# Holding back the first feed-forward weight loads until the first normalised half has returned from DRAM

## The diff under test

The load of the first FFN piece `('g',0,0)` also waits on the two transfers that bring the first half back into `BBC`. The `u`, `d` and `w_ada` pieces stand behind it in the same in-order queue and so come later too. The other loads, the compute instructions and their order are the same.

```diff
             self.plan = list(plan)
             self.pi = 0
+            self.gate = {}
...
                 else:
                     src = SCR[skey][0][:, :, :]
                     rd = [SCR[skey][1]]
+            rd = rd + self.gate.get(key, [])
             S.dma('pool', v, src, reads=rd, writes=[buf], sem='A%d' % k)
...
         finish_half(0)
+        AR.gate[('g', 0, 0)] = [b for _, b in BBC[0]]
         steps(c1, 4)
         for h in range(4):
             AR.release(('pw1', h))
```

## The program it belongs to

```
def conv_module(h, ctx, ...):
    a = h @ w_pw1 + b_pw1
    z = a[..., :D_MODEL] * sigmoid(a[..., D_MODEL:])
    full = concatenate([ctx, z], axis=1)
    y = depthwise_conv(full, w_dw) + b_dw             # 31 taps
    y = silu(layernorm(y, ln_g, ln_b))
    return y @ w_pw2 + b_pw2, full[:, -CONV_CTX:, :]
def swiglu(h, w_gate, w_up, w_down):
    return (silu(h @ w_gate) * (h @ w_up)) @ w_down
# each layer, with shift, scale and gate from the conditioning vector:
x = x + g1 * mixer(modulate(rmsnorm(x, norm_mix_g[i]), sh1, sc1))
x = x + g2 * swiglu(modulate(rmsnorm(x, norm_ffn_g[i]), sh2, sc2), ...)
```

## Where the time went without the edit

| what | value |
|---|---|
| time, median of 3 runs | 1973.54 us (1970.57 to 1976.2) |
| profiled execution: time | 1972.97 us |
| its span, core 0 (slowest) | 1971.4 us |
| spans of all cores | 1948.6 to 1971.4 us |
| TensorE busy | 1683.1 us, 85% |
| TensorE idle before the matmuls that read `BBC` | 21.1 us |
| VectorE, ScalarE busy | 985.4 us, 589.7 us |
| chain that ended last: TensorE, DMA, VectorE, ScalarE | 66%, 10%, 10%, 8% |

### One profiled run, no edit

The page is one execution under the profiler, slowest core; times in us unless marked ns, Lnnn a source line. Parts: engine busy times, 40 slices in busy tenths (PEclk is TensorE's granted clock), DMA queues, the critical chain, the costliest instruction groups (busy, mean ns, idle before and its releaser), DMA issues.

```text
span 1971.4 us, 27871 instructions; the slowest of 8 cores (1948.6 to 1971.4 us)
## 1 busy us (share of the span) xinstructions
PE 1683.1 (85%) x10184; PEld 816.5 (41%) x10184; DVE 985.4 (50%) x1615; ACT 589.7 (30%) x834; POOL 83.7 (4%) x112
## 2 busy tenths in 40 slices
PE   1487875959799999998888888987789999999986
PEld 0134533523344444443344443443334444444443
DVE  1346672683543446435555655564635433453457
ACT  1334562673511101113323342424442111111143
POOL 1000010000000000000000000000000000000000
PEclk8698987988899999999988999999989999999998
DMA  9964599015451315440337662347240302241013
GB/s 165 148 173 91 78 157 217 28 49 162 65 71 23 54 27 78 64 76 5 43 86 131 128 150 65 128 86 171 86 86 1 65 1 33 36 75 20 1 50 123
DMA packets 108202, 162.39 MB, mean 82 GB/s; under 512 B 3328, under 2 KB 82944, under 8 KB 103298
## 3 DMA queue, kind: packets, MB, share of 16 engines
q0 software_dynamic: 79696, 104.48, 31.7%
q1 hardware_dynamic: 28372, 56.12, 9.3%
HBM read 214.07 MB, written 27.72 MB: 123 GB/s over the span
## 4 chain that ended last, share of the span: by engine, by line
PE 66%; DMA 10%; DVE 10%; ACT 8%; issue 5%; DVEq 0%; ACTq 0%; POOL 0%; SPq 0%; POOLq 0%
PE PS L443 62%; PE PS L452 4%; DMA Wada<-w_ada 3%; DMA Wpw<-w_pw 2%; DMA scr_b<-BBR 1%; ACT L464 1%; DMA scr_z<-ZT 1%; ACT HF L464 1%; DVE X L480 1%; DVE gTM L480 1%; DVE ST L1429 1%; DVE gRS L486 1%; ACT HB L464 1%; DMA Wgo<-scr_wo 1%; DVE fRS L486 1%
## 5 line engine op out<-in xcount | busy, mean ns | idle before, releaser
L443 PE MATMUL PS<-HF,Wg 128*128 128x512 bf16 x1408 | 340.3, 385 | 32.4 <-ACT HF L464 31.4
L443 PE MATMUL PS<-HF,Wu 128*128 128x512 bf16 x1408 | 335.2, 381 | 0.0
L443 PE MATMUL PS<-HID,Wd 128*128 128x512 bf16 (+1 forms) x1440 | 319.5, 379 | 15.8 <-DVE HID L468 14.4
L468 DVE TENSOR_TENSOR HID<-SGT,PS 128x512 bf16<-128x512 f32 x176 | 120.7, 687 | 407.2 <-PE PS L443 381.9
L480 DVE SCALAR_TENSOR_TENSOR X<-PS,MOD,X 128x512 f32<-128x512 f32 (+1 forms) x392 | 262.7, 733 | 104.0 <-PE PS L443 103.9
L464 ACT ACTIVATE SGT<-PS 128x512 f32<-128x512 f32 x176 | 104.7, 596 | 693.1 <-PE PS L443 629.6
L443 PEld LDWEIGHTS PS<-HF,Wg 128*128 128x128 bf16 x1408 | 138.2, 99 | 201.0 <-issue 42.6
L443 PEld LDWEIGHTS PS<-HID,Wd 128*128 128x128 bf16 x1440 | 140.9, 99 | 183.5 <-issue 28.9
L443 PEld LDWEIGHTS PS<-HF,Wu 128*128 128x128 bf16 x1408 | 138.5, 98 | 169.5 <-issue 7.1
L443 PE MATMUL PS<-HB,Wpw 128*128 128x512 bf16 x512 | 122.6, 400 | 36.9 <-DMA Wpw<-w_pw 23.7
L443 PE MATMUL PS<-Wv,H 128*128 128x512 bf16 x512 | 125.1, 389 | 17.7 <-DVE MOD L468 11.5
(11 more groups left out here) (181 smaller groups left out, 1434.7 us busy)
## 6 DMA issues: line engine op xcount, KB each, us to landing
Wada<-w_ada POOLq DMA_DIRECT2D x24, 1024.0 KB, 12.1
Wgu<-scr_wu POOLq DMA_DIRECT2D x12, 1024.0 KB, 5.3
Wgo<-scr_wo POOLq DMA_DIRECT2D x12, 1024.0 KB, 5.2
X<-xp SPq DMA_DIRECT2D x10, 1024.0 KB, 20.1
Wg<-w_gate POOLq DMA_DIRECT2D x10, 1024.0 KB, 12.1
Wu<-w_up POOLq DMA_DIRECT2D x10, 1024.0 KB, 14.6
Wd<-w_down POOLq DMA_DIRECT2D x10, 1024.0 KB, 11.4
Wpw<-w_pw POOLq DMA_DIRECT2D x6, 1024.0 KB, 23.4
```

What stands on the lines that cost most here:

```text
L443: ins = pe.matmul(out, lhsT=l, rhs=r, start=(first and i == 0), stop=(last and i == n - 1))
L468: return S.comp('dve', lambda v, o=out, a=in0, b=in1, op=op: v.tensor_tensor(out=o, in0=a, in1=b, op=op), reads, writes)
```

## Measured

The edit saved 1.1% of the run time.

| what | before | after |
|---|---|---|
| time, median | 1974.45 us | 1953.23 us |
| ratio of the times, with its 95% interval | | 0.9894 (0.9874 to 0.9913) |
| profiled execution: time | 1972.97 us | 1953.39 us |
| its span, slowest core | 1971.4 us (core 0) | 1951.8 us (core 3) |
| spans, mean of the 8 cores | 1962.5 us | 1942.9 us |

The medians are 21.2 us apart (the median before, 1973.54 us ahead of the prediction, has a fourth run in it now).

The account below looks back on a forecast made before the run. The prediction took TensorE, where the change acts, to be bound by a DRAM round trip: 21 us of idle time closed less 3 us for the X reload gives 18 us, so 1955.5 us, range 1948 to 1969 us.

Parts of the forecast that it names:

- the string bounds TensorE, and two of its links are swollen: DRAM round trip on the SP queue: two links took 19.28 and 14.84 us against medians 6.1 and 3.7, excess 24.3 us.
- the whole idle stretch of TensorE before the matmuls that read `BBC` closes: TensorE from near 312 to 333.35 us: the whole idle stretch of 21.1 us closes if the 24.3 us excess goes.
- `BBC` would land near 309 us, before TensorE needs it at 312: End of the round trip: without the 24.3 us excess, BBC lands near 309 us, before TensorE needs it at 312.
- the moved loads, which now collide with the reload of `X`, cost 3 us: Behind BBC: weights run against the X reload, and a late piece stalls VectorE and TensorE; 3 us taken off.
- the forecast gain of 18 us: Whole kernel: 21 us of closed idle time less 3 us for the X reload, giving 1955.5 us.
- the moved weights come in time: First FFN weights: their first matmul, at 396.83 us before, would stand near 376, over 60 us after the gate opens.

## Review

### Why the prediction was right

**The main cause.** The kernel is 21.2 us faster (1974.45 to 1953.23 us) because four 1 MB weight loads no longer run beside the DRAM round trip of the first half. That round trip is a string of transfers on one in-order queue, where each readback is issued when its store has landed and the next store right behind it. In it, the store `scr_b` of the first part of the normalised half went from 19.28 to 7.23 us and the store `scr_z` behind it from 14.84 to 7.28 us, 19.6 us together, and TensorE ran out of other work before the string ended. It is the traffic and not the wait: with the wait kept and the same loads also issued at their old time, the ratio to the kernel before was 0.9992 (0.9949 to 1.0035) and `scr_b` took 18.50 us again; with no wait and the loads cut to a sixteenth, the string was quick and the first `BBC` matmul started at 310.4 us, against 309.3 with the change and 330.6 before.

**That the string bounds TensorE, and two of its links are swollen: right.** The prediction took the medians of the same transfers, 6.1 us for `scr_b` and 3.7 us for `scr_z`, as their length without the loads, which makes an excess of 24.3 us. Measured, the two gave back 19.6 us, since `scr_z` still took 7.28 us and not 3.7, and `scr_b` 7.23 us and not 6.1.

**That the whole idle stretch of TensorE before the matmuls that read `BBC` closes, 21.1 us: wrong in its parts.** That idle time fell from 20.0 to 5.2 us in the mean of the cores, by 14.8 us. Another wait, which the prediction did not have, gave 7.1 us more. The convolution matmuls of the second half wait for `ZR<-scr_z`, the readback that is issued right behind the first link of the same string, and their idle time fell from about 10.5 to about 3.4 us. On core 6, before and after (in total, times, longest):

```profile
PE PS L452 <- DMA ZR<-scr_z: 11.6, 1, 11.6
PE PS L454 <- DMA ZR<-scr_z: 4.2, 1, 4.2
```

From the issue of this readback to the matmul that it feeds passed 12.3 us before and 5.0 us after, in the mean. Against that, the waits for `U`, which VectorE makes for the convolution, grew from 1.0 to 3.3 us. The three come to 19.6 us, which fits the idle time of TensorE from 262 us to the `BBC` matmul, down from 31.5 to 12.3 us. The rest of the 21.3 us by which that matmul came earlier, 1.8 us, is idle time that was gone before 262 us, where the change does not act yet, and lies within the scatter of the traces there. So it is partly luck that the forecast's 21 us came so near: the wait that it counted closed by 14.8 of 20.0 us only, and one that it did not count made up for it.

On the slowest core the trace put the `ZR` wait, of 8.8 us, down to a ScalarE operation, `BBR`. Six of the other cores had `ZR<-scr_z` there, at 9.6 to 11.7 us, and on the slowest too the matmul started 12.3 us after the issue of the readback.

**That `BBC` would land near 309 us, before TensorE needs it at 312: wrong on both sides.** On the slowest core it landed at 311.4 us, since the excess was over-sized by 4.7 us while the string began 1.6 us earlier. And with the `ZR` wait shortened TensorE had run out of work at 306.4 us there (311.57 less 5.15 us of idle time), so 5 us of idle time stayed.

**That the moved loads, which now collide with the reload of `X`, cost 3 us: too much.** The `X` pieces did land later, 28.8 us after issue in place of 22.3 on the slowest core. But TensorE was busy for all 22 us of the stretch from 312 to 334 us, in which they landed, and the stage from the first `BBC` matmul to the first FFN matmul took 64.3 us with the change, 64.0 us before it, and 63.6 us with the loads cut to a sixteenth. The price is under 1 us. So the forecast gain of 18 us was short of the 21.2 us by about the 3 us that were taken off, and the 21 us it started from was the right size made of two waits, not one.

**That the moved weights come in time: right.** They were issued at 311.97 us, the gate piece landed 28.1 us later and the down piece 38.3 us after its issue, and the first reader started at 376.18 us, released by VectorE.

**What the time of the loads decides.** With the loads released by the first part of `BBC`, some 18 us earlier, the second `scr_b` and the last transfer into `BBC` took 28.9 us in place of 14.3, and the first `BBC` matmul was 15.1 us later than with the change; the ratio to the kernel before was 0.9969 (0.9928 to 1.001). With one load of four left in its old place the first `BBC` matmul was 4.3 us later, at a ratio of 0.9919 (0.9864 to 0.9974).

The Trainium skill, DMA: Bandwidth & Descriptors, in the section Rules for kernel authors, says that spreading transfers over issuing engines does not help since all "run on the same 16 DMA engines and interleave". The traces fit it: the string was issued by SyncE and the weights by GpSimd, and `scr_b` took 19.28 us beside the weights and 7.23 us without them.

What stays open: how much of the slowing is the core's own 16 DMA engines and how much is memory that several cores read at the same moment. All cores run the same program, and no run here separates the two.

### What to carry to other kernels

Where an engine idles behind a string of dependent transfers, compare each link with the same transfer in a quiet stretch; the excess, not the length of the string, is the most that moving other traffic can win there (24.3 us by the medians here, of which 19.6 came back). Bulk loads that are needed late belong after the last link, into a stretch in which the compute engines have work: released one part too early they took back 15.1 of 21.3 us here. Before you count a wait by the slowest core alone, look at what ended it on the other cores.

### What the runs showed of the hardware

The megabytes of the page's queue lines undercount the loads that convert from f32 to bf16 on the way. The lines of the kernel after, for the two main queues (packets, MB, share of the 16 engines' span) and for memory:

```profile
q0 software_dynamic: 79696, 104.48, 31.3%
q1 hardware_dynamic: 28372, 56.12, 9.3%
HBM read 214.07 MB, written 27.72 MB: 124 GB/s over the span
```

And of the kernel in which the four loads are also issued at their old time, and so twice:

```profile
q0 software_dynamic: 83344, 108.67, 32.4%
HBM read 222.46 MB, written 27.72 MB: 126 GB/s over the span
```

Four loads more are 4.19 MB by the queue's count and 8.39 MB by that of memory: the first counts the bf16 that arrives, the second the f32 that is read. By the queue's count the first queue costs 0.30% of the span for each MB and the second 0.17%, and the conversion looks dear. But 24 loads of the first queue, 25.2 MB, read bf16 that the kernel wrote itself; the other 79.3 MB were read as 158.6 MB. That makes 183.8 MB read and 0.17% for each, the same as on the second queue, an estimate over the whole span. No cost of the conversion beyond its f32 source shows in it.

It bears on the stretches above: from 272 to 312 us both kernels moved about the same by the count, 192 and 196 GB/s, but with the weight loads the engines were at a share of 1.05 and without them at 0.74. A stretch with converting loads in it can be full at a rate that looks modest. The packets of the two queues also differ in size, 1.3 and 2.0 KB in the mean by the same count, and no run here varies the packet size alone.
